# Weight matmuls of the beta/decay columns and the windowed value sum: one plain-float32 matmul against three rounded-float32 matmuls

## The edit

The 16 beta/decay columns are now multiplied as the other units are: the raw weights are split into hi and lo parts, padded with zeros to 128 columns, and three float32r matmuls of 128x512 run for each of 8 slices and 2 halves against `h_hi` and `h_lo`. The scaling with the norm's weight and root is then no longer needed on this path, and the 16 rows are turned by transposes. In the window stage the values are kept as hi and lo parts in a padded layout of five 64-column blocks (blocks 1 and 3 hold the two groups, the rest are zero), so that each head's matmul uses all 128 columns and adds zeros to the other head's half. The probabilities are split too: ScalarE writes `p_hi`, VectorE subtracts to get `p_lo`, and the buffers of the two parts are single where `PT` was double. Each block and head takes three float32r matmuls of 128x256 in place of one plain float32 matmul. The lists of semaphore names, changed to match, are left out below.

```diff
@@ -479,9 +479,9 @@
                 w_g = [sb(f"norm_w{s}", [P, KC, P]) for s in range(2)]
                 g = g_next
                 ba_w = sb("ba_w", [P, KC, N_BA])
-                ba_g = sb("ba_g", [P, KC, 32])
-                ba_rows = sb("ba_rows", [P, S])
-                ba_sel = sb("ba_sel", [P, N_BA])
+                ba_hi = sb("ba_hi", [P, KC, P], F32R)
+                ba_lo = sb("ba_lo", [P, KC, P], F32R)
+                ba_rows = sb("ba_rows", [N_BA, S])
                 par = sb("decay_par", [P, 2, 8])
                 tmp = sb("decay_tmp", [P, 2, NT, N_BA])
                 total = sb("decay_total", [P, 2, NT, 8])
@@ -576,21 +576,21 @@
                                 last.then_inc(q[f"sum{s}"], 1)
                         if k == 0:
                             total_squares(pe).then_inc(q["total"], 1)
-                    pe.wait_ge(q["ba_scaled"], START + 1)
+                    pe.wait_ge(q["ba_lo"], START + 1)
                     pe.wait_ge(q["lo"], START + 2 * KC)
                     for half in range(2):
                         for k in range(KC):
-                            j = k % 4
-                            last = nc.tensor.matmul(bank(4 + half)[32 * j:32 * j + 32, :], ba_g[:, k, :],
-                                                    xT[:, k, half * HALF:(half + 1) * HALF], start=k < 4, stop=k >= 4)
+                            for n, (lhs, rhs) in enumerate(((ba_hi, h_hi), (ba_lo, h_hi), (ba_hi, h_lo))):
+                                last = nc.tensor.matmul(bank(4 + half), lhs[:, k, :],
+                                                        rhs[:, k, half * HALF:(half + 1) * HALF],
+                                                        start=(k == 0 and n == 0), stop=(k == KC - 1 and n == 2))
                     last.then_inc(q["ba_sum"], 1)
                     with pe.Fori(1, 2) as i:
                         units(i)
-                    pe.wait_ge(q["ba_sel"], START + 1)
                     pe.wait_ge(q["ba_rows"], START + 1)
                     for t in range(NT):
-                        last = nc.tensor.matmul(bank(6)[:, t * N_BA:(t + 1) * N_BA], ba_rows[:, t * P:(t + 1) * P],
-                                                ba_sel[:], start=True, stop=True)
+                        last = nc.tensor.transpose(bank(6)[:, t * N_BA:(t + 1) * N_BA],
+                                                   ba_rows[:, t * P:(t + 1) * P], ident[0:N_BA, 0:N_BA])
                     last.then_inc(q["ba_turned"], 1)
                     with pe.Fori(2, 3) as i:
                         units(i)
@@ -661,13 +661,15 @@
                         nc.vector.tensor_tensor(h_lo[:, k, w], hf[j % 2], h_hi[:, k, w].bitcast(F32), ALU.subtract)\
                             .then_inc(q["lo"], 1)
 
-                    nc.vector.memset(ba_g[:], 0.0).then_inc(q["ba_pad"], 1)
-                    nc.vector.tensor_reduce(ba_sel[:], ident.rearrange("p (j i) -> p i j", i=32)[:, 0:N_BA, :], AX_X, ALU.add)\
-                        .then_inc(q["ba_sel"], 1)
+                    for pad in (ba_hi, ba_lo):
+                        nc.vector.memset(pad[:].bitcast(F32), 0.0).then_inc(q["ba_pad"], 1)
                     dve.wait_ge(q["ba_in"], START + 16)
-                    dve.wait_ge(q["ba_pad"], START + 1)
+                    dve.wait_ge(q["ba_pad"], START + 2)
+                    nc.vector.tensor_copy(ba_hi[:, :, 0:N_BA], ba_w[:]).then_inc(q["ba_hi"], 1)
+                    dve.wait_ge(q["ba_hi"], START + 1)
+                    nc.vector.tensor_tensor(ba_lo[:, :, 0:N_BA], ba_w[:], ba_hi[:, :, 0:N_BA].bitcast(F32), ALU.subtract)\
+                        .then_inc(q["ba_lo"], 1)
                     dve.wait_ge(q["g_in"], START + 16)
-                    nc.vector.tensor_tensor(ba_g[:, :, 0:N_BA], ba_w[:], cols(g, N_BA), ALU.mult).then_inc(q["ba_scaled"], 1)
                     dve.wait_ge(q["root"], START + 1)
                     for j in range(2 * KC):
                         k, w = j // 2, slice(j % 2 * HALF, (j % 2 + 1) * HALF)
@@ -685,8 +687,7 @@
                         nc.vector.tensor_tensor(ev[s][:], pairs[s][:].rearrange("p a b -> p (a b)"), rstd[:], ALU.mult)\
                             .then_inc(q[f"out{s}"], 1)
                     dve.wait_ge(q["ba_sum"], START + 1)
-                    nc.vector.tensor_tensor(ba_rows[:], pairs[2][:].rearrange("p a b -> p (a b)"), rstd[:], ALU.mult)\
-                        .then_inc(q["ba_rows"], 1)
+                    nc.vector.tensor_copy(ba_rows[:], pairs[2][0:N_BA].rearrange("p a b -> p (a b)")).then_inc(q["ba_rows"], 1)
                     dve.wait_ge(q["ba_turned"], START + 1)
                     nc.vector.tensor_copy(ba[:].rearrange("p t n -> p (t n)"), bank(6)[:, 0:NT * N_BA]).then_inc(q["ba_out"], 1)
                     dve.wait_ge(q["ba_out"], START + 1)
@@ -743,8 +744,9 @@
                     hi.append(sb(f"win_hi{r}", [P, S], F32R))
                 k_of = lambda g: (hi[3 * g], lo[3 * g])
                 q_of = lambda g, uu: (hi[3 * g + 1 + uu], lo[3 * g + 1 + uu])
-                V = sb("win_v", [P, NT, 2 * HD])
-                v_turned = pairs[0][:].rearrange("p a (t s) -> p (a t) s", s=P)
+                v_hi, v_lo = sb("win_v_hi", [P, NT, 5 * HD], F32R), sb("win_v_lo", [P, NT, 5 * HD], F32R)
+                both = lambda v: v[:].rearrange("p t (b d) -> p t b d", d=HD)[:, :, 1:4:2, :]
+                v_turned = pairs[0][:].rearrange("p a (t b d) -> p (a t) b d", b=2, d=HD)
 
                 ZX = [[X[4], X[5]], [nc.alloc_sbuf_tensor_at(f"win_zx{uu}", [P, S], F32, offset=x_at[1 + uu])
                                      for uu in range(2)]]
@@ -757,7 +759,7 @@
                 PR = SM
                 VX = nc.alloc_sbuf_tensor_at("win_vx", [P, S], F32, offset=sm_at)
                 p_at = top[0]
-                PT = [sb(f"win_p{j}", [P, 3, 2, 2 * P]) for j in range(2)]
+                p_hi, p_lo = (sb(f"win_p_{n}", [P, 3, 2, 2 * P], F32R) for n in ("hi", "lo"))
                 XR = [nc.alloc_sbuf_tensor_at(f"win_xr{r}", [P, S], F32, offset=p_at + 4 * S * r if r < 3 else hi_at[5])
                       for r in range(4)]
                 xr_of = lambda r: XR[min(r, 3)]
@@ -924,7 +926,7 @@
                         if i == 0:
                             pe.wait_ge(q["lo"], START + 3 * g + 2 + uu)
                         if n < 2:
-                            pe.wait_ge(q["v_tok"], START + 1)
+                            pe.wait_ge(q["v_lo"], START + 1)
                         else:
                             pe.wait_ge(q["masked"], START + n - 1)
                         (q_hi, q_lo), (k_hi, k_lo) = q_of(g, uu), k_of(g)
@@ -940,7 +942,7 @@
                         o = (3 - nb) * P
                         pe.wait_ge(q["probs"], START + n + 1)
                         if n:
-                            pe.wait_ge(q["p_kept"], START + n)
+                            pe.wait_ge(q["p_lo"], START + n)
                         for h in range(2):
                             for b in range(nb):
                                 last = nc.tensor.transpose(pairs[2][:, h, b * P:(b + 1) * P],
@@ -951,14 +953,16 @@
 
                         g = j // NT
                         _, first, nb, _ = window(2 * j)
-                        pe.wait_ge(q["p_kept"], START + 2 * j + 2)
+                        pe.wait_ge(q["p_lo"], START + 2 * j + 2)
                         if j:
                             pe.wait_ge(q["gated"], START + j)
                         for b in range(nb):
-                            for h in range(2):
-                                last = nc.tensor.matmul(bank(6)[h * HD:(h + 1) * HD, 0:2 * P],
-                                                        V[:, first + b, g * HD:(g + 1) * HD], PT[j % 2][:, b, h, :],
-                                                        start=b == 0, stop=b == nb - 1)
+                            for c, (a, p) in enumerate(((v_hi, p_hi), (v_hi, p_lo), (v_lo, p_hi))):
+                                for h in range(2):
+                                    at = (1 + 2 * g - h) * HD
+                                    last = nc.tensor.matmul(bank(6)[:, 0:2 * P], a[:, first + b, at:at + P], p[:, b, h, :],
+                                                            start=(b == 0 and c == 0 and h == 0),
+                                                            stop=(b == nb - 1 and c == 2 and h == 1))
                         last.then_inc(q["summed"], 1)
 
                     side_half(0)
@@ -1000,13 +1004,12 @@
                             act.wait_ge(q["scored"], START + 2 * NT)
                         nc.scalar.activation(ZT[g][:, uu, :], ZX[g][uu][:], ACT.Tanh, scale=0.5).then_inc(q["tanh"], 1)
 
-                    def keep(n):
+                    def high_part(n):
                         _, _, nb, _ = window(n)
                         act.wait_ge(q["turned"], START + n + 1)
-                        if n % 2 == 0 and n >= 4:
```

(35 more changed lines are left out.)

## The program it belongs to

```python
D_MODEL = 1024; SEQ = 1024; DEPTH = 2; HEAD_DIM = 64
A_Q_HEADS = 8; A_KV_HEADS = 2; WINDOW = 128; A_BLOCK = 128
...
def windowed_gqa(q, k, v, sink, cos, sin):
    ...
    kw, vw = band(k), band(v)              # the block before, the block itself, the block behind
    s = jnp.einsum('bnqhgd,bnkhd->bnhgqk', qb, kw).astype(jnp.float32) * (HEAD_DIM ** -0.5)
    ...
    p = jax.nn.softmax(jnp.concatenate([s, sink_col], axis=-1), axis=-1)[..., :-1]
    o = jnp.einsum('bnhgqk,bnkhd->bnqhgd', p.astype(v.dtype), vw)
    return o.reshape(bsz, seq, A_WIDTH)
...
for l in range(DEPTH):
    h = rmsnorm(x, norm_g[l])
    proj = jnp.einsum('bsd,de->bse', h, w_in[l])
    (a_q, a_k, a_v, a_z, ..., c_b, c_a, gate_logits) = jnp.split(proj, offsets, axis=-1)
    o_a = windowed_gqa(a_q, a_k, a_v, a_sink[l], cos, sin)
    ...
    beta = jax.nn.sigmoid(c_b)             # 8 columns
    g = -jnp.exp(c_a_log[l]) * jax.nn.softplus(c_a + c_dt_bias[l])   # 8 columns
    ...
```

## Where the time went without the edit

| what | value |
|---|---|
| time, median of 3 runs | 2820.04 us (2819.2 to 2827.99) |
| the profiled execution's own time | 2820.04 us |
| its span | 2818.1 us |
| PE (TensorE matmul) busy | 2681.0 us, 95% of the span |
| DVE (VectorE) busy | 1473.8 us, 52% |
| ACT (ScalarE) busy | 1142.1 us, 41% |
| POOL (GpSimd) busy | 1242.4 us, 44% |
| granted TensorE clock, mean | 0.984 |
| PE, DVE and ACT busy from 180 to 420 us (most of layer one's window stage lies here) | 228.65, 117.55 and 95.53 us of 240 |
| longest waits of PE before a side matmul from 150 to 400 us | 5.4, 3.7 and, four together, 3.9 us |

### Its profile

The page is one execution under the profiler, slowest core; times in us unless marked ns, Lnnn a source line. Parts: engine busy times, 40 slices in busy tenths (PEclk is TensorE's granted clock), DMA queues, the critical chain, the costliest instruction groups (busy, mean ns, idle before and its releaser), DMA issues. The chain is left out here.

```text
span 2818.1 us, 39096 instructions
## 1 busy us (share of the span) xinstructions
PE 2681.0 (95%) x15158; PEld 2139.3 (76%) x15158; DVE 1473.8 (52%) x1835; ACT 1142.1 (41%) x1894; POOL 1242.4 (44%) x1128
## 2 busy tenths in 40 slices
PE   8989999999999999999999999899999999999998
PEld 4867767777778789778757677677777887897787
DVE  5136527776467343476240555377764764335742
ACT  3124425666365414341120344266663653244211
POOL 2464335443365450265434643444433654303753
PEclk9999999999999999999999999999999999999999
DMA  6253224232355545754243532333224664567442
GB/s 210 92 150 98 90 81 123 90 98 68 123 183 186 188 151 156 239 178 132 82 153 97 147 101 75 119 100 98 83 68 135 194 197 161 161 162 266 146 122 105
DMA packets 394072, 380.89 MB, mean 135 GB/s; under 512 B 90144, under 2 KB 332448, under 8 KB 393888
## 3 DMA queue, kind: packets, MB, share of 16 engines
q1 hardware_dynamic: 354912, 296.39, 34.8%
q10 hardware_dynamic: 38976, 82.00, 7.8%
HBM read 248.22 MB, written 130.09 MB: 134 GB/s over the span
## 5 line engine op out<-in xcount | busy, mean ns | idle before, releaser
L266 PE MATMUL pair<-h_hi,w_hi 128*128 128x512 f32 x1792 | 739.1, 412 | 74.1 <-PEq L203 39.2
L266 PE MATMUL pair<-h_hi,w_lo 128*128 128x512 f32 x1792 | 707.8, 395 | 0.0
L266 PE MATMUL pair<-h_lo,w_hi 128*128 128x512 f32 x1792 | 707.7, 395 | 0.0
L246 POOL TENSOR_TENSOR w_hi<-w_stage,masks 128x256 fp32r<-128x256 f32 x312 | 258.2, 859 | 640.9 <-PE pair L266 605.2
L266 PEld LDWEIGHTS pair<-h_hi,w_hi 128*128 128x128 f32 x1792 | 341.8, 191 | 196.1 <-issue 82.7
L266 PEld LDWEIGHTS pair<-h_hi,w_lo 128*128 128x128 f32 x1792 | 341.7, 191 | 75.5
L266 PEld LDWEIGHTS pair<-h_lo,w_hi 128*128 128x128 f32 x1792 | 342.7, 191 | 70.1 <-issue 5.3
L281 ACT ACTIVATE ev<-pair 128x512 f32<-128x512 f32 x224 | 132.9, 593 | 456.5 <-PE pair L266 455.6
L251 POOL TENSOR_TENSOR w_lo<-w_stage,w_hi 128x256 fp32r<-128x256 f32 x312 | 249.5, 831 | 6.1
L1691 POOL TENSOR_TENSOR w_lo<-w_stage,w_hi 128x256 fp32r<-128x256 f32 x128 | 149.9, 1201 | 169.0 <-ACT w_hi L1805 169.0
L1446 ACT ACTIVATE diff_p<-pair,diff_stat 128x1024 f32<-128x1024 f32 x128 | 143.1, 1118 | 126.1 <-DVE diff_stat L1549 122.2
(11 more groups left out here) (287 smaller groups left out, 4882.0 us busy)
## 6 DMA issues: line engine op xcount, KB each, us to landing
w_stage<-in_w_in SPq DMA_DIRECT2D x132, 512.0 KB, 4.1
proj<-ev ACTq DMA_DIRECT2D x132, 512.0 KB, 2.7
gate<-proj SPq DMA_DIRECT2D x48, 512.0 KB, 3.7
prep_x<-proj SPq DMA_DIRECT2D x24, 512.0 KB, 4.2
resid<-xT SPq DMA_DIRECT2D x16, 512.0 KB, 5.8
diff_vx<-proj SPq DMA_DIRECT2D x16, 512.0 KB, 3.3
prep_g<-gc_rows SPq DMA_DIRECT2D x16, 512.0 KB, 5.3
qd_t<-prep_eg SPq DMA_DIRECT2D x16, 512.0 KB, 2.6
```

The source lines that it names most:

```text
L246: last = nc.gpsimd.tensor_tensor(w_hi[s][:, part], w_stage[s][:, part], bcast(ones, PIECE), ALU.mult)
L266: last = nc.tensor.matmul(bank(self.banks[half]), a[s][:, c, :], b[:, c, w], start=(c == 0 and n == 0), stop=(c == KC - 1 and n == 2))
```

## Timing with the edit

The edit cost 1.1% of the run time.

| what | before | changed |
|---|---|---|
| time, median | 2820.03 us (2819.2 to 2827.99, 4 runs) | 2853.03 us (2849.86 to 2854.64, 4 runs) |
| ratio over all runs on record (13 of the changed kernel), 95% interval | | 1.0113, 1.01 to 1.0126 |
| span of the profiled execution | 2818.1 us | 2849.7 us |
| PE busy | 2681.0 us, 95% | 2707.7 us, 95% |
| VectorE busy | 1473.8 us | 1538.1 us |

The account below looks back on a forecast made before the run. TensorE was taken to set the pace. 2 x (7.3 - 0.5 + 10.5) = +34.6 us, plus 2 us for waits, on 2820 us gave 2856 us, between 2845 and 2871.

Parts of the forecast that it names:

- TensorE paces both places: Window stage and projection: TensorE sets the pace, so its gain or loss in these products reaches the end nearly in full.
- VectorE would still have room: Window stage: VectorE, busy half of the time, gets about one subtraction a step and has room for it.
- Beta/decay sum +7.3 us a layer: Projection: 16 plain float32 matmuls of 3.57 us become 48 float32r ones of 10.9 us, +7.3 us a layer.
- The turning of the 16 rows: Projection: turning 16 rows by transposes instead of matmuls gives back perhaps 0.5 us.
- Value sum +10.5 us a layer: Window stage: each block goes from 0.48 to 0.72 us, over 44 block sums, +10.5 us a layer.
- The waits: Window stage: transposes wait for the subtraction in steps with only half a side product; 2 us added.
- A clock granted in full, the way to end faster: Whole kernel: clock granted in full instead of 0.984, at most 45 us back, about 2810 us; chance of faster 0.02.

## Afterwards

### Why the prediction was right, and where it was not

The prediction was 2856 us (2845 to 2871); the changed kernel took 2853.03 us against 2820.03 before. The main cause of the loss is TensorE's own time: three float32r matmuls over the whole array cost more than one plain float32 matmul whose small outputs were laid side by side on parts of the array. The beta/decay sum went from 3.57 to 11.0 us a layer, and the value sums between the first and the last of layer one from 20.43 to 29.73 us. The whole stretch between these two went from 193.56 to 205.49 us, and about 5 us of that are new waits, told below. With the beta/decay part alone the kernel took 2834.23 us against 2822.29 on the same chip, and with the window part alone 2839.98 against 2820.87.

- **TensorE paces both places, so its loss reaches the end: held.** Leaving out one of the three products of the value sum took 9.85 us off the value sums in that stretch, for 84 matmuls, so 0.117 us each, the distance at which they start; the stretch itself fell by 7.1 us, as longer waits and a spell at the lower clock took the rest. That VectorE would still have room held for its busy time only (1473.8 us before, 1538.1 changed).
- **Beta/decay sum +7.3 us a layer: held**, measured +7.4. The matmuls are the same kind as the units behind them and kept their pace of 0.23 us. The turning of the 16 rows gave back 1.1 us where 0.5 was guessed.
- **Value sum +10.5 us a layer: close.** The sums themselves grew by 9.3 us, and by 0.4 more in the last one (1.02 to 1.42 us, as the other sums over two blocks). The 44 block sums a layer are right, though not as 4 x 11: a layer has 16 value sums, 4 over two blocks and 12 over three. Not foreseen: the work around them got 2.4 us shorter in layer one. The side product ahead of a value sum went from 5.67 to 5.58 us, and the transposes behind one from 0.81 to 0.75 us. These are the places where the kernel before changed from whole-array matmuls to ones of 64 columns and back. The Trainium skill, "TensorEngine Tiling (Array Packing)", Tiling Modes, says that a change of tiling mode drains TensorE; the trace agrees, at about 0.15 us for each pair of changes. The type of the matmuls changes at these places too, and no run changes the tiling alone; but a side product ahead of float32 transposes, which use the whole array, took 5.58 us in both kernels.
- **The waits: missed in place and in size.** The prediction said that the transposes would wait for the subtraction, and added 2 us. No transpose waited in the trace. The subtraction stands before the next step's mask in VectorE's order, the mask before the exponentials, and ScalarE empties the side product's bank only behind those; so TensorE waited for that eviction, 38.0 us in place of 28.6. Without the subtraction, and with the matmuls kept, the stretch from the first to the last value sum of layer one fell from 205.49 to 200.52 us and the waits to 29.4 us. So the subtraction cost 5 us a layer, and by its place in the queue: moved behind the mask and the maximum two steps on, with VectorE's work the same, it left 29.0 us of these waits. About half of the gain was lost again, as transposes and value sums then waited for it (202.74 us), and the kernel's time of 2850.5 us does not tell it from the changed kernel's.
- **The sum came out in part by luck, because errors cancelled.** The prediction added up to +36.6 us. The terms measured are 2 x (7.4 - 1.1) = 12.6 us for the beta/decay part and 11.93 + 11.67 = 23.6 us for the window stretches of the two layers: 36.2 us, against 31.6 between the two spans. The 4.6 us that came back lie outside these stretches, and no term stood for them. They came back in layer one behind the window stage: the changed kernel's matmuls stand 19.5 us behind those of the kernel before at 755 us, and 14.2 us at 1417 us. About 3.6 us of that lie at three starts of stages where the lower clock covered less of TensorE's work (behind two of them, after 4.0 us of idle time in both kernels, it lasted 3.4 us in place of 6.8), and most of the rest are shorter waits for other engines. Whether the change brings either was not settled.
- **A clock granted in full, the way to end faster: did not happen.** Its mean was 0.984 in both. But it set how well whole-program times tell small effects: with the third product left out, the time fell by 8 us and not by 21, while the clock spent 115 us at its lower level in place of 88.

No run here shows the three float32r products on the two halves of the array side by side. Whether that could keep the old packing stays open.

### What to carry to other kernels

Before a plain float32 matmul is replaced by several float32r ones, look at how many columns its output has. In the kernel before, full-width plain matmuls of 128x512 started 0.86 us apart (from 28 to 51 us, two records each, 0.43 us from record to record) against 0.226 for float32r, but four packed on column groups came at 0.223 us each, and two packed on halves at 0.242 us for 256 columns against 0.118: there the three float32r products took 3.1 and 1.46 times as long. And when a new step is put into an in-order queue, follow what stands behind it through the other queues, since a subtraction of 0.95 us on an engine that is half idle can delay the eviction that TensorE waits for.

### What the runs showed of the hardware that was not expected

Packing on column groups repaid the whole price of plain float32: the same 0.22 to 0.23 us for a matmul of 128x512 as with float32r on the full width. The Trainium skill, "TensorEngine Tiling (Array Packing)", Tiling Modes, says that tiles work independently of each other; the trace agrees, with 16 matmuls in 3.57 us on four column groups.

The clock can fall to its lower level in the middle of a busy stage, and the length of the idle time ahead of it does not alone decide that. In the run without the third product it fell after a wait of 1.95 us in layer one, for 3.4 us, and after one of 1.59 us in layer two, but not after another of 1.95 us there; in the kernel before, idle 2.48 us at 2552 us was followed by no fall. At the starts of most stages it fell while TensorE stood still for 4 to 6 us, or just behind that. The seven profiled executions, each of another kernel, spent 86 to 115 us of their spans at the lower level. That difference is worth up to 14.5 us of TensorE's work, and so more than the 9.4 us of waits that two of the runs were made to find.
